# The residual's update behind the first mixer: four of its eight additions go from VectorE to GpSimd

**Profiler page.** The page is one execution under the profiler, slowest core; times in us unless marked ns, Lnnn a source line. Parts: engine busy times, 40 slices in busy tenths (PEclk is TensorE's granted clock), DMA queues, the critical chain, the costliest instruction groups (busy, mean ns, idle before and its releaser), DMA issues.

```text
span 2263.6 us, 26948 instructions
## 1 busy us (share of the span) xinstructions
PE 2202.9 (97%) x9678; PEld 1723.9 (76%) x9678; DVE 1106.7 (49%) x1962; ACT 657.6 (29%) x1125; POOL 1488.1 (66%) x734
## 2 busy tenths in 40 slices
PE   7999999999999999999999999999999999999997
PEld 3878776767888887788777888887778777888886
DVE  5789984884334104666544222104877844222101
ACT  3413235122222103344333111103555534111100
POOL 3767675657777787544368777887332348877785
PEclk9999999999999999999999999999999999999999
DMA  5323222742233332222122222332122212223332
GB/s 229 107 80 93 84 78 95 256 149 94 93 93 94 102 102 87 72 75 75 47 74 93 93 94 96 97 102 93 59 70 68 67 59 81 93 93 94 101 102 83
DMA packets 56372, 216.00 MB, mean 95 GB/s; under 512 B 6216, under 2 KB 6216, under 8 KB 53088
## 3 DMA queue, kind: packets, MB, share of 16 engines
q1 hardware_dynamic: 52992, 206.96, 27.8%
q10 hardware_dynamic: 3296, 7.91, 1.1%
HBM read 212.70 MB, written 2.15 MB: 95 GB/s over the span
## 4 chain that ended last, share of the span: by engine, by line
PE 76%; DVE 12%; POOL 5%; issue 4%; ACT 2%; DMA 1%; DVEq 0%; SPq 0%; POOLq 0%; ACTq 0%
PE ps L369 59%; DVE y L1978 5%; POOL w_hi L940 2%; POOL w_lo L946 2%; PE ps L406 2%; PE ps L1285 1%; PE ps L594 1%; PE ps L1255 1%; PE ps L392 1%; PE ps L1160 1%; PE ps L396 1%; PE ps L393 1%; PE ps L705 1%; DVE qk L1989 1%; PE ps L1382 1%
## 5 line engine op out<-in xcount | busy, mean ns | idle before, releaser
L946 POOL TENSOR_TENSOR w_lo<-raw,w_hi 128x1024 fp32r<-128x1024 f32 x335 | 814.5, 2431 | 200.7 <-ACT w_hi L1821 176.8
L940 POOL TENSOR_TENSOR w_hi<-raw,ones 128x1024 fp32r<-128x1024 f32 x304 | 581.2, 1912 | 437.8 <-DMA raw<-in_wstream 437.1
L369 PE MATMUL ps<-u_hi,w_hi 128*128 128x512 f32 x1760 | 716.4, 407 | 3.8 <-POOL w_lo L946 1.5
L369 PE MATMUL ps<-u_lo,w_hi 128*128 128x512 f32 x1760 | 695.5, 395 | 0.0
L369 PE MATMUL ps<-u_hi,w_lo 128*128 128x512 f32 x1760 | 695.2, 395 | 0.0
L369 PEld LDWEIGHTS ps<-u_hi,w_hi 128*128 128x128 f32 x1760 | 331.5, 188 | 83.4 <-issue 6.3
L369 PEld LDWEIGHTS ps<-u_hi,w_lo 128*128 128x128 f32 x1760 | 330.2, 188 | 80.3
L369 PEld LDWEIGHTS ps<-u_lo,w_hi 128*128 128x128 f32 x1760 | 331.0, 188 | 75.9 <-issue 3.9
L369 PE MATMUL ps<-f_lo,w_hi 128*128 128x512 f32 x528 | 208.6, 395 | 0.0
L369 PE MATMUL ps<-f_hi,w_hi 128*128 128x512 f32 x528 | 208.6, 395 | 0.0
L369 PE MATMUL ps<-f_hi,w_lo 128*128 128x512 f32 x528 | 208.6, 395 | 0.0
(11 more groups left out here) (357 smaller groups left out, 2947.2 us busy)
## 6 DMA issues: line engine op xcount, KB each, us to landing
raw<-in_wstream SPq DMA_DIRECT2D x342, 512.0 KB, 3.5
ada_buf<-in_ada SPq DMA_DIRECT2D x16, 1024.0 KB, 6.0
ada_start<-in_ada SPq DMA_DIRECT2D x8, 1024.0 KB, 16.8
cbc<-decay_rows ACTq DMA_DIRECT2D x7, 512.0 KB, 3.5
x<-in_xT SPq DMA_DIRECT2D x1, 2048.0 KB, 7.9
bc<-gate_rows ACTq DMA_DIRECT2D x4, 512.0 KB, 5.3
out_T<-x ACTq DMA_DIRECT2D x8, 256.0 KB, 2.2
prm<-in_params SPq DMA_DIRECT2D x1, 357.5 KB, 3.0
```

The costliest lines, as they stand in the source:

```text
L369: last = nc.tensor.matmul(out, a, b, start=(start and k == 0 and i == 0), stop=(stop and k == nk - 1 and i == 2))
L940: g.tensor_tensor(w_hi[slot][:], raw[slot][:], ones[:, 0:1].to_broadcast([P, D]), ALU.mult).then_inc(chunk_hi, 1)
L946: g.tensor_tensor(w_lo[slot][:], raw[slot][:], w_hi[slot][:].bitcast(f32), ALU.subtract).then_inc(chunk_split, 1)
```

**Timings so far.**

- median of 3 runs: 2265.8 us (2265.29 to 2267.87)
- the profiled execution, its own time: 2265.48 us
- its span, first to last instruction: 2263.6 us
- busy: PE, DVE, ACT, POOL: 97%, 49%, 29%, 66%
- mean granted TensorE clock: 0.992

**Computes.**

```python
mix = jnp.concatenate([h, y], axis=-1) @ w_out[l]
x = x + g1 * rms_norm(mix, mix_post_g[l])
u = rms_norm(x, ffn_pre_g[l]) * (1.0 + sc2) + sh2
up = causal_dwconv(u @ ffn_up[l], ffn_conv_w[l], ffn_conv_b[l])
```

**Change tried.** In `norms[1]` the even tiles take the road that `norms[6]` has. DVE writes `t0`, `t2`, `t4`, `t6` over `m` in SBUF and goes on; POOL waits for `t{n}` and adds, `x{n}` = x + m. DVE still does both steps of the odd tiles, whose product goes to banks 4 and 6 in turn. ACT's square of an even tile waits for POOL, that of an odd tile for DVE. DVE, ahead of step 5, also waits for POOL's last addition. Nothing else of the kernel changes.

```diff
-                if pre is None:
+                if pre != "late":
                     order = [step for n in range(KT) for step in ([f"t{n}", f"x{n}"] if n % 2 else [f"t{n}"])]
                     self.px = Steps(ctx, nc, name + "_poolx", [f"x{n}" for n in range(0, KT, 2)])
...
                 if N.post:
-                    act.wait_ge(N.vx.sem, N.vx.at(f"x{n}"))
+                    S = N.vx if n % 2 else N.px
+                    act.wait_ge(S.sem, S.at(f"x{n}"))
...
-        if N.pre is None:
+        if N.post and N.pre != "late":
             for n in range(0, KT, 2):
                 pool.wait_ge(N.vx.sem, N.vx.at(f"t{n}"))
                 N.px.did(nc.gpsimd.tensor_tensor(x[:, n, :], x[:, n, :], m[:, n, :], ALU.add), f"x{n}")
...
-                t = N.new(n)[:] if N.pre == "late" else ps[4 + 2 * ((n if N.pre else n // 2) % 2)][:]
-                if N.pre is None and n % 2 == 0:
+                t = N.new(n)[:] if N.pre == "late" else ps[4 + 2 * (n // 2 % 2)][:]
+                if N.pre != "late" and n % 2 == 0:
                     t = m[:, n, :]
...
-                if N.pre is None and n % 2 == 0:
+                if N.pre != "late" and n % 2 == 0:
                     continue
...
             dve.wait_ge(N.a2.sem, N.a2.at("rstd"))
+            if N.post:
+                dve.wait_ge(N.px.sem, N.px.at(f"x{KT - 2}"))
```

**After the run.** About level: a run takes 0.18% more time than it did.

The changed kernel took 2269.7 us (median of 20 runs, 2265.97 to 2273.53); the kernel before took 2265.8 us (20 runs, 2262.0 to 2270.15). The ratio is 1.0018, with a 95% interval of 1.0011 to 1.0025, so +2.5 to +5.7 us. The forecast was 2270.4 us. The profiled execution has a span of 2268.4 us where the earlier trace rows have 2263.6, and its own time is 2270.18 us.

What follows compares the result with a forecast made beforehand. PE was taken to bound the kernel. At the norm, 5.97 us later start less (10.85 - 9.81) gave +4.93, less 0.30 about +4.6; 2265.5 became 2270.1, plus 0.3 for the median 2270.4 us, range 2267.8 to 2272.4.

Steps and rivals of the forecast that it cites:

- The step that decided: POOL's queue at the norm: first addition can't begin before the fourth chunk's split ends at 493.63, though `t0` is ready at 488.2.
- The start of the sums: At the norm, PE's first sum starts at about 495.60 instead of 489.63, 5.97 us later.
- The length of the sums: PE's eight sums at the norm take 9.81 us instead of 10.85; an earlier clock rise takes off another 0.30.
- A reading that was too strong: ACT's third and fourth squares waited for PE's slower sums, although `x2` and `x3` had long been there.
- the open term: Time from the first sum until PE's clock rises: 3.52 to 5.29 us at three places, mean 4.70 taken.
- the likeliest case: At the norm: queue behind the split, clock rise 3.5 to 5.5 us after the start; +4.0 to +5.1 us, 75 in 100.
- later than at any place seen: Rival at the norm: clock rises later, or POOL's additions are slower beside DVE; +6 to +9 us, 7 in 100.
- A POOL free in time: Rival at POOL's first addition: splits done by 488.2, sums end 0.5 to at most 2.9 us earlier; 4 in 100.
- A full clock from the start: Rival at PE's sums: clock full early, eight sums take 6.9 us; +2.0 us, 2267.8 us; 8 in 100.
- taken up behind the norm: Rival behind the norm: delay absorbed, as by weights arriving in time; 0 to +2 us, 6 in 100.
- the 0.2% border: Whole kernel: 0.2%, or 4.5 us, can't be told from no change; 42 of the likeliest 75 above, 33 below.

Runs made afterwards that it cites:

- Undoing the place in the queue: Changed kernel with POOL's four additions ahead of the fourth chunk's split; 15.03 us between the two inverse roots' logarithms (19.41 changed, 14.45 before); 2266.5 us, ratio 1.0005.
- three looks: Three profiles of the unaltered changed kernel; 19.41, 18.98 and 19.48 us between the two inverse roots' logarithms, against 14.45 before the change.
- tile 6 alone: Changed kernel, but POOL adds only tile 6, behind all four splits, DVE doing the other tiles; 14.53 us between the inverse roots' logarithms (14.45 before).
- the odd squares first: Changed kernel with ACT's squares in the order 1, 3, 5, 7, 0, 2, 4, 6; 15.50 us between the inverse roots' logarithms (14.45 before).
- filling: Changed kernel with nine useless PE matmuls ahead of the first sum: 2267.4 us, ratio 1.0013. Kernel before with two such matmuls: ratio 0.9996.
- the additions ahead of the last two splits: Changed kernel with POOL's additions ahead of the third and fourth chunks' splits; 13.43 us between the inverse roots' logarithms (14.45 before); 2264.2 us, ratio 0.9999.

**Why the prediction held.**

**The bound and the queue.** The step that decided, POOL's additions behind the fourth split, came as told: 493.90 against 493.63 forecast. The 0.27 us are the splits, the last of which ended 0.32 us later in this run. The wait of ACT's first square, the end of the odd tiles (495.68 against 495.72), the third and later squares released by PE, and the unchanged rest of the kernel are all in the profile. Undoing the place in the queue took 4.4 of the 4.96 us away.

**The start of the sums.** Forecast 5.97 us later, measured 6.30 (9.87 less 3.57): the 0.27, and the first logarithm, which stood 0.04 us earlier.

**The length of the sums.** I took 9.81 less 0.30, so 9.5 us, and measured 9.54. That fit is luck: it hides two terms that missed in opposite ways. The rise of the clock came 3.66 us after the start where I took 4.70, which makes the sums shorter by half of the difference, 0.5 us. And at full speed a sum didn't take 0.86 us throughout, as PE's weight loads in the profile after show:

```profile
500.45 0.30 PEld L437 LDWEIGHTS ps<-sq,mean_w 128*128 128x128 f32 x2 [0.75 <-ACT sq L489]
501.31 0.30 PEld L437 LDWEIGHTS ps<-sq,mean_w 128*128 128x128 f32 x2 [0.56 <-ACT sq L489]
502.36 0.30 PEld L437 LDWEIGHTS ps<-sq,mean_w 128*128 128x128 f32 x2 [0.75 <-ACT sq L489]
503.22 0.30 PEld L437 LDWEIGHTS ps<-sq,mean_w 128*128 128x128 f32 x2 [0.56 <-ACT sq L489]
```

The distances are 0.86 and 1.05 in turn, a mean of 0.95. I had taken the pace from matmuls that wait for nothing; the sums share two buffers with ACT's squares and wait for them. Five sums at full speed, 0.09 us longer each, are about the 0.5 us that the earlier rise had saved.

**A reading that was too strong.** I wrote that `x2` and `x3` had long been there when their squares started. The timeline of DVE before has their additions so:

```profile
491.00 0.69 DVE L539 TENSOR_TENSOR x<-x,ps 128x512 f32<-128x512 f32 x1
...
492.39 0.69 DVE L539 TENSOR_TENSOR x<-x,ps 128x512 f32<-128x512 f32 x1
```

They ended 0.1 us before the square at 491.80 and 0.4 us before the one at 493.51. PE was behind DVE there, but by little. The sum doesn't use the reading.

**The rise of the clock.** 3.66, 2.93 and 4.12 us after the start in three looks, 5.29 before: the open term was open indeed, and 2.93 lies outside the 3.5 to 5.5 that I gave the likeliest case. Against the 4.70 taken, the 3.66 moved the cost by 0.5 us. In two other kernels it rose later than at any place seen before the change: 5.96 us with tile 6 alone, 6.48 with the odd squares first. The Trainium skill, TensorE: Matmul & The Clock Gate, section What's actually happening, has the number of slow matmuls vary between runs of one kernel, and the three looks, runs of one kernel, agree.

**The rivals.** A POOL free in time was run: it gives 1.0 us, not the 0.5 forecast for the slow sums, as the sums had the half clock for 3.4 us only. A full clock from the start was run with filling: the sums take 7.6 us, where the forecast's bound said 6.9, again the pace. The delay wasn't taken up behind the norm in the pair of profiles shown, and the medians bear that out.

**The whole.** Three profiles of the change have +4.5 to +5.0 us at the norm; the medians differ by 3.9, with an interval of 2.5 to 5.7. These agree. Whether POOL's splits end earlier against PE in some of the 20 runs, as they did in three of the other kernels' profiles (6.34 to 6.68 us behind the logarithm), and so lower the median, stays open. The forecast lay 0.7 us above the measured median. Its chances put the 0.2% border in the middle of the likeliest case, and the measured ratio, 1.0018, is just below the border, on the side to which they gave 33 of its 75.

**What to carry to other kernels.**

Before work goes to an engine with a low busy share, look at its timeline at that very moment and at what stands ahead in its own order: here POOL was busy for 66% in the mean and idle for 25 us, but only behind the split that the new work was queued to. A late helper does no harm where its tile comes late in the consumer's order and its input is made first, though here that gained only 0.2 us; a late tile at the head of a consumer's order holds back all the ready ones. And an engine that is taken off a chain gains no more than the next chain allows, so reckon the sums' chain, at the clock that they really get, before counting DVE's saved instructions.

**What the runs showed of the hardware.**

Eight float32 sums of 128x512 took 9.17 to 9.58 us in three profiles when PE had been idle for 8.2 us ahead of them, and 7.64 us when matmuls without use had filled that time, at a granted clock of 1.00 throughout. The same filling ahead of sums that wait for a slower producer gave 0.01 us. How long the clock stayed full after PE's last narrow matmul was different each time: it fell 0.4 us after its end before the change (488.09), 1.65 us in the changed kernel (489.31), and 3.6 us with the additions ahead of the last two splits (494.02), 1.07 us into the sums. GpSimd's addition of 128x512 float32 took 1.26 to 1.28 us in all kernels, alone or beside DVE, whose own, with one input in PSUM, took 0.69.
